# Expert down weights loaded two neighbouring rows to a partition, with gate and up columns taken by parity

**Trace summary.** The page is one execution under the profiler, slowest core; times in us unless marked ns, Lnnn a source line. Parts: engine busy times, 40 slices in busy tenths (PEclk is TensorE's granted clock), DMA queues, the critical chain, the costliest instruction groups (busy, mean ns, idle before and its releaser), DMA issues. The chain is left out here.

```text
span 1937.9 us, 27310 instructions
## 1 busy us (share of the span) xinstructions
PE 1483.5 (77%) x7059; PEld 708.6 (37%) x7060; DVE 891.1 (46%) x1847; ACT 427.4 (22%) x871; POOL 362.7 (19%) x598
## 2 busy tenths in 40 slices
PE   5787896948799777788854998875877778877781
PEld 1222433424344333334322465533433334333330
DVE  1598014545465444445427123724644444444444
ACT  3021212102212222212213202711222222222221
POOL 0100011333122222222210000003322222222210
PEclk9897997979899888889886999988988988899896
DMA  8834563649999999999959300026999999999974
GB/s 340 331 111 168 201 237 123 240 159 375 379 387 378 381 386 383 372 361 374 381 221 398 126 32 22 1 82 266 375 395 400 403 387 377 363 403 393 377 301 159
DMA packets 123620, 559.48 MB, mean 289 GB/s; under 512 B 19568, under 2 KB 20896, under 8 KB 84142
## 3 DMA queue, kind: packets, MB, share of 16 engines
q1 hardware_dynamic: 102518, 517.49, 69.6%
q0 software_dynamic: 19200, 37.90, 5.9%
q10 hardware_dynamic: 1848, 3.43, 0.6%
HBM read 543.44 MB, written 32.10 MB: 297 GB/s over the span
## 5 line engine op out<-in xcount | busy, mean ns | idle before, releaser
L1459 PE MATMUL ps<-W,moe_xT 128*64 128x256 f32 x1984 | 276.5, 427 | 128.8 <-issue 105.7
L1459 PE MATMUL ps<-W,att_qT 128*64 128x256 f32 x1632 | 228.6, 429 | 105.6 <-issue 60.4
L1538 DVE STREAM_TRANSPOSE att_qT<-att_v 32x256 f32<-32x256 f32 x616 | 268.1, 435 | 82.2 <-issue 46.2
L1538 DVE STREAM_TRANSPOSE moe_xT<-moe_xg 32x256 f32<-32x256 f32 x528 | 229.7, 435 | 76.3 <-issue 51.2
L1459 PEld LDWEIGHTS ps<-W,moe_xT 128*64 128x64 f32 x1984 | 149.5, 151 | 257.7 <-issue 213.9
L1459 PEld LDWEIGHTS ps<-W,att_qT 128*64 128x64 f32 x1632 | 123.8, 153 | 211.5 <-issue 176.0
L1556 DVE TENSOR_TENSOR att_tmp<-att_tmp,ps 128x256 f32<-128x256 f32 x64 | 27.0, 421 | 240.1 <-ACT att_tmp L1578 239.9
L1556 DVE TENSOR_TENSOR moe_hf<-moe_sl,ps 128x256 f32<-128x256 f32 x64 | 27.0, 421 | 229.1 <-ACT moe_sl L1578 229.0
L1462 PE MATMUL ps<-W,att_qT 128*128 128x512 f32 x208 | 103.9, 647 | 24.5 <-issue 19.9
L1507 PE MATMUL ps<-W,moe_hfT 128*64 128x512 f32 x496 | 118.7, 600 | 3.0 <-issue 3.0
L616 PE MATMUL ps<-hT,W 128*128 128x512 f32 x192 | 95.7, 645 | 5.0 <-PEq L214 5.0
(11 more groups left out here) (327 smaller groups left out, 1636.4 us busy)
## 6 DMA issues: line engine op xcount, KB each, us to landing
W<-in_moe_w_gate SPq DMA_DIRECT2D x128, 1024.0 KB, 14.8
W<-in_moe_w_up SPq DMA_DIRECT2D x128, 1024.0 KB, 25.3
W<-in_moe_w_down SPq DMA_DIRECT2D x128, 1024.0 KB, 21.3
W<-in_ada_w SPq DMA_DIRECT2D x48, 1024.0 KB, 7.4
W<-y_scratch SPq DMA_DIRECT2D x18, 1024.0 KB, 13.4
W<-in_da_w_qkv SPq DMA_DIRECT2D x6, 2048.0 KB, 9.7
W<-in_cf_w_in SPq DMA_DIRECT2D x3, 2048.0 KB, 23.2
W<-in_cf_w_out SPq DMA_DIRECT2D x1, 4096.0 KB, 13.0
```

Of the source, the lines that this page charges most:

```text
L1459: mm = pe.matmul(up_bank(s)[j * SMALL:(j + 1) * SMALL, :, 0:P], xT[:, s % 2, k, 0:SMALL], up_weights(s, k)[:, :, j * P:(j + 1) * P], start ...
L1538: last = dve.transpose(xT[p * BLK:(p + 1) * BLK, s % 2, :, t * BLK:(t + 1) * BLK], xg[t * BLK:(t + 1) * BLK, s, :].rearrange("t (k p) -> t ...
```

**Timings so far.**

| what | value |
|---|---|
| median of the timed runs | 1942.55 us |
| the profiled execution | 1939.68 us, span 1937.9 us |
| PE (TensorE matmul) busy | 1483.5 us, 77% |
| PEld (weight load) busy | 708.6 us, 37% |
| DVE (VectorE) busy | 891.1 us, 46% |
| ACT (ScalarE) busy | 427.4 us, 22% |
| POOL (GpSimd) busy | 362.7 us, 19% |
| bytes moved by DMA | 559.48 MB, mean 289 GB/s |
| expert loops, roughly | 430 to 970 us and 1300 to 1850 us of the span |

**Reference program.**

```python
def swiglu(x, w_gate, w_up, w_down):
    return (jax.nn.silu(x @ w_gate) * (x @ w_up)) @ w_down
...
    xb = h[row_tok].reshape(n_blocks, MOE_BLOCK, dm)
    yb = lax.map(lambda a: swiglu(a[0], w_gate[a[1]], w_up[a[1]], w_down[a[1]]), (xb, block_e))
```

**Patch.** The down weights of the routed experts are put into SBUF with rows 2p and 2p + 1 on partition p, where rows p and 128 + p stood. So that the transposed hidden values meet the right rows, the up product takes the even columns of gate and of up into one block of 128 and the odd ones into the other: its moving operand reads every second float32 of the weight tile, where it read neighbours. What is written to PSUM, and everything from there to the down product, keeps its layout. The shared expert is as before.

```diff
         else:
-            sp.dma_start(wd(m, s), io["moe_w_down"][r.layer, e].rearrange("(k p) n -> p k n", p=P)).then_inc(r.d_in[s], 16)
+            sp.dma_start(wd(m, s), io["moe_w_down"][r.layer, e].rearrange("(p k) n -> p k n", p=P)).then_inc(r.d_in[s], 16)
...
     def up_bank(s):
-        return m.ps[:, 2 + s % 2, :].rearrange("p (g n) -> p g n", g=2)
+        return m.ps[:, 2 + s % 2, :].rearrange("p (g j n) -> p g j n", g=2, j=2)
...
     def up_weights(s, k):
-        return m.W[:, s, 0:4096].rearrange("p (g k n) -> p g k n", g=2, k=KC)[:, :, k, :]
+        return m.W[:, s, 0:4096].rearrange("p (g k n j) -> p g k j n", g=2, k=KC, j=2)[:, :, k, :, :]
...
                     for j in range(2):
-                        mm = pe.matmul(up_bank(s)[j * SMALL:(j + 1) * SMALL, :, 0:P], xT[:, s % 2, k, 0:SMALL], up_weights(s, k)[:, :, j * P:(j + 1) * P],
+                        mm = pe.matmul(up_bank(s)[j * SMALL:(j + 1) * SMALL, :, 0, :], xT[:, s % 2, k, 0:SMALL], up_weights(s, k)[:, :, j, :],
                                        start=(k == 0), stop=(k == KC - 1))
```

**Forecast.** The prediction took the DMA engines to limit both expert loops. Merging down pieces was to save 3 to 15 us over 128 experts, taken as 8, with the stride hidden on TensorE, giving 1935 us, range 1920 to 1945 us.

**After the run.** The kernel needs nearly the same time, 0.37% less.

The changed kernel takes 1936.06 us (median of 7 runs, 1931.57 to 1937.53) where the kernel before takes 1942.55 us (7 runs, 1939.15 to 1945.42): a ratio of 0.9963, with a 95% interval of 0.9950 to 0.9975. That is 6.5 us less by the medians. The profiled execution took 1934.44 us, its span is 1932.7 us.

A forecast was written before the change was run, and what follows sets the result against it.

The forecast's parts named there:

- The DMA engines limit the expert loops: Both expert loops: DMA share 1.01 and 1.02, TensorE busy 443 us of 540 and 76 of 100; cheaper transfers shorten them.
- A piece has a price, and 8 KB pieces save half of it: Down load: 128 pieces of 8 KB replace 256 of 4 KB; each merge saves 3 to 9 ns, up to 15.
- three stretches with different piece sizes: Stretches at full DMA share: 417 GB/s with mostly 8 KB pieces, 410 to 414 with 4 KB, 387 with 2 KB.
- The sum: 3 to 15 us, 8 taken: Down loads: eight merges save 25 to 120 ns an expert, 3 to 15 us over 128 experts; 8 us taken.
- a discount for parts of the loops that DMA doesn't limit: Expert loops: parts not limited by DMA to the last, so 8 us was taken from 3 to 15 us.
- The stride hides in TensorE's float32 products: Up products: reading every second word was expected to hide in 427 ns for 256 columns, four cycles a column.
- the prediction's slow case: Up products slowed by a quarter, 16 times 107 ns an expert, add 100 us, ending at 2043 us; slower: chance 0.10.
- the prediction's other argument: TensorE in the expert loops: even some nanoseconds more for the up products would fall into its idle fifth.

**Why the prediction was right.**

The prediction was 1935 us, within 1920 to 1945 us, and faster; measured were 1936.06 us. The range took in the 1942.55 us of the kernel before, so the number alone says little. The mechanism, a price for each piece in loops that the DMA engines limit, held; one step, on TensorE, did not.

**The DMA engines limit the expert loops: held.** Their share is 1.00 to 1.02 in the loops before and after. Holding each expert's gate and up loads back by 3.4 us left the time at 1936.54 us, against 1936.62 us for the changed kernel beside it. A cheaper transfer shortens these loops and an earlier issue doesn't.

**A piece has a price, and 8 KB pieces save half of it: held. This is the main cause of the outcome.** With the same rows in the same order and the same products, but each partition's 8 KB written as two pieces of 4 KB, the kernel took 1943.35 us, 7.3 us more than the 1936.06 us of the change, so the whole gain was gone. Each DMA engine then handles 128 experts times 8 pieces more, so a piece costs 7.1 ns; by the ratios of the two kernels to the one before, 1.0011 and 0.9963, it is 9 ns. The forecast took 3 to 9 ns, up to 15, from the rates of three stretches with different piece sizes. In the one read as 8 KB pieces, 1270 of 2475 packets had that size, about five sixths of the bytes, so the price came out somewhat low: from 70 to 80 us, where nearly all bytes came in 8 KB pieces, the rate was 419 GB/s and not 417. With gate and up cut to 4 KB pieces instead of down it took 1950.59 us, and with all three cut 1952.07 us. From 384 to 768 pieces an expert that is 16.0 us, or 5.2 ns a piece. In one profiled execution of each, layer 1's loop took 556.1, 559.6, 562.2 and 566.2 us with 384, 512, 640 and 768 pieces an expert, or 6.6 ns a piece over its 64 experts. So the price is 5 to 9 ns, and whether it stays the same as pieces are added is open.

The Trainium skill, "DMA: Bandwidth & Descriptors", section "Why small descriptors are slow (HBM only)", gives two such costs: about three cycles of an internal bus for each packet and 32 bytes of descriptor for each operation. The trace agrees that there is a price even at 4 KB; no run here divides the 7.1 ns between the two.

**The sum: 3 to 15 us, 8 taken, 6.5 measured.** The 8 us came from a discount for parts of the loops that DMA doesn't limit. No run tests that discount by itself, and the price of a piece was known only within a factor of three or more, so that 8 lies so near 6.5 is partly luck.

**The stride hides in TensorE's float32 products: this step failed.** The prediction read 427 ns for 256 columns as four cycles a column, with room for a slower read. The 427 ns are a mean of durations, most of them 379 ns and some up to 690 ns (16 rows took 3.56 us in a stretch with a granted clock of 0.54 and 1.95 us at 1.00), and the durations overlap: 16 such rows of the trace took 1.95 us in all, 122 ns each, so the 427 ns showed no such room. With the stride 16 of them take 2.03 us. With the stride alone in layer 1, the down load as before, the mean went from 428 to 436 ns; with the new load alone it stayed at 428 ns. An expert has 32 such rows, not the 16 that the prediction's slow case counted, and its two groups of 16 cost 0.16 us more, some 10 us over the 64 experts of a layer. What kept that out of the time was the prediction's other argument, that a fifth of TensorE is idle: the stride alone in layer 1 gave 1942.80 us, ratio 1.0001 (0.9988 to 1.0014). The Trainium skill, "SBUF — State Buffer", in its note on SBUF cachelines of 16 bytes, has up to four float32 as a stride that is free. Here a stride of two float32 costs 4% of the up products, and the measurement decides.

**Not foreseen: SyncE's queue.** With fewer pieces its load instructions took 124 us in the two loops where they had taken 356 us, the most visible change in the trace, and it is worth nothing here: it turned into a longer wait for TensorE (277 to 392 us in layer 1's window).

**What to carry to other kernels.**

Where the DMA share of a stretch is at 1, count pieces as well as bytes. Here the layout that gives each partition one contiguous run in HBM and in SBUF was worth some 5 to 9 ns for every piece that it saved on an engine, even between 4 and 8 KB, and the other side could follow the permuted rows for little. Whether it pays elsewhere depends on an engine with idle time that can take the stride. The most visible change in a trace needn't be the cause. Before an earlier issue is credited, put the delay back by itself, and longer than it was: a delay of 1.2 us, at a ratio of 0.9981 (0.9968 to 0.9993), left the question open here, and one of 3.4 us settled it.

**What the runs showed of the hardware.**

- A load instruction of SyncE takes 0.33 to 0.38 us in the changed kernel (medians), while over half of the up loads took 2 us or more, up to 7, in the kernel before. The hold goes with the pieces, not the bytes: with 384, 512, 640 and 768 pieces an expert the instructions took 124, 359, 614 and 844 us in the same two windows. That the queue runs short of room is the reading that fits; no run shows it directly.
- Two register reads by SyncE (with a semaphore increment) delayed what follows by 1.2 us, six by 3.4 us, some 0.6 us each.
- A moving operand with a step of two float32 made 16 rows of up products take 2.03 us instead of 1.95 us.
- The load queue's busy time rose by 35 us from 384 to 768 pieces an expert with the same bytes, 11 ns for each piece on an engine, and the kernel's time by 16.0 us.
